# Opening of a two-layer decoder trunk: order of the first loads, engine of two copies and two additions, place of one sum

**Profiler page.** How to read it: one execution, slowest core, us unless ns; L and a number is a source line. 1 busy time by engine, 2 the same in 40 slices (tenths; PEclk the granted TensorE clock), 3 DMA queues, 4 the chain that set the end, 5 groups by cost and what they waited for, 6 DMA issues and landing times.

```text
span 1256.1 us, 17138 instructions
## 1 busy us (share of the span) xinstructions
PE 1218.0 (97%) x5374; PEld 853.5 (68%) x5374; DVE 1082.0 (86%) x1310; ACT 837.4 (67%) x1095; POOL 51.6 (4%) x71
## 2 busy tenths in 40 slices
PE   6999989999989999999999999999999999999997
PEld 2445767777767776776776776776776776776765
DVE  4677898788889878998998998998998998998997
ACT  3125544444455758777777777777777777777875
POOL 1102100000000101000000000000000000000000
PEclk9999999999999999999999999999999999999999
DMA  9998858898859447999999999999999999999980
GB/s 351 356 386 284 268 180 300 291 317 289 316 202 336 140 167 278 381 387 356 384 388 350 384 388 346 385 388 345 385 389 345 386 389 346 386 388 345 399 307 33
DMA packets 196238, 409.59 MB, mean 326 GB/s; under 512 B 6708, under 2 KB 45628, under 8 KB 195940
## 3 DMA queue, kind: packets, MB, share of 16 engines
q1 hardware_dynamic: 192100, 393.82, 86.0%
q0 software_dynamic: 4096, 15.25, 3.7%
HBM read 401.70 MB, written 7.34 MB: 326 GB/s over the span
## 4 chain that ended last, share of the span: by engine, by line
PE 81%; DVE 10%; issue 3%; ACT 3%; DMA 1%; SPq 1%; DVEq 0%; ACTq 0%
PE bank L2032 21%; PE bank L2033 21%; PE bank L2034 21%; PE bank L2193 5%; PE bank L2039 3%; PE bank L2043 2%; DVE w_lo L1340 2%; PE bank L2040 2%; DVE more_lo L1340 2%; DVE ada_acc L1392 2%; DMA raw<-in_w_ada 1%; PE bank L2527 1%; ACT w_hi L857 1%; PE bank L2070 1%; ACT more_hi L857 1%
## 5 line engine op out<-in xcount | busy, mean ns | idle before, releaser
L1340 DVE TENSOR_TENSOR w_lo<-raw,w_hi 128x1024 fp32r<-128x1024 f32 x366 | 441.8, 1227 | 59.0 <-ACT w_hi L857 56.8
L857 ACT ACTIVATE w_hi<-raw 128x1024 fp32r<-128x1024 f32 x366 | 383.4, 1058 | 129.4 <-PE bank L2034 113.9
L1340 DVE TENSOR_TENSOR more_lo<-raw,more_hi 128x1024 fp32r<-128x1024 f32 x264 | 315.2, 1220 | 13.8 <-ACT more_hi L857 13.3
L857 ACT ACTIVATE more_hi<-raw 128x1024 fp32r<-128x1024 f32 x264 | 276.4, 1061 | 59.9 <-PE bank L2034 59.8
L2032 PE MATMUL bank<-w_hi,hgT_hi 128*96 128x512 f32 x352 | 140.2, 398 | 0.3 <-DVE w_lo L1340 0.3
L2033 PE MATMUL bank<-w_hi,hgT_lo 128*96 128x512 f32 x352 | 139.1, 395 | 0.0
L2034 PE MATMUL bank<-w_lo,hgT_hi 128*96 128x512 f32 x352 | 138.0, 392 | 0.0
L1392 DVE SCALAR_TENSOR_TENSOR ada_acc<-raw,silu_c,ada_acc 128x512 f32<-128x512 f32 x152 | 114.8, 755 | 18.0 <-DMA raw<-in_w_ada 11.1
L2032 PE MATMUL bank<-more_hi,hgT_hi 128*96 128x512 f32 x320 | 127.2, 397 | 1.2 <-DVE more_lo L1340 1.2
L2033 PE MATMUL bank<-more_hi,hgT_lo 128*96 128x512 f32 x320 | 126.3, 395 | 0.0
L2034 PE MATMUL bank<-more_lo,hgT_hi 128*96 128x512 f32 x320 | 125.4, 392 | 0.0
(11 more groups left out here) (334 smaller groups left out, 1749.6 us busy)
## 6 DMA issues: line engine op xcount, KB each, us to landing
raw<-in_moe_w_gate SPq DMA_DIRECT2D x88, 1024.0 KB, 8.6
raw<-in_moe_w_up SPq DMA_DIRECT2D x88, 1024.0 KB, 8.9
raw<-in_moe_w_down SPq DMA_DIRECT2D x88, 1024.0 KB, 9.6
raw<-in_w_ada SPq DMA_DIRECT2D x48, 1024.0 KB, 11.0
raw<-in_w_in SPq DMA_DIRECT2D x20, 1024.0 KB, 11.6
raw<-in_ffn_w_gate SPq DMA_DIRECT2D x11, 1024.0 KB, 5.4
raw<-in_ffn_w_up SPq DMA_DIRECT2D x11, 1024.0 KB, 8.0
raw<-in_ffn_w_down SPq DMA_DIRECT2D x11, 1024.0 KB, 11.1
```

Source lines behind the costliest of these rows:

```text
L857: act.activation(like(hi_of(s)), src, ACT.Copy).then_inc(hi_done, 1)
L1340: dve.tensor_tensor(like(lo_of(s)), src, like(hi_of(s).bitcast(F32)), ALU.subtract).then_inc(split_done, 1)
```

**Timings so far.**

| | before |
|---|---|
| time, median of 3 (lowest to highest) | 1258.56 us (1258.34 to 1259.27) |
| span of the profiled execution | 1256.1 us |
| PE busy | 1218.0 us (97%) |
| DVE busy | 1082.0 us (86%) |
| ACT busy | 837.4 us (67%) |
| POOL busy | 51.6 us (4%) |
| DMA, mean over the span | 326 GB/s, 409.59 MB |
| granted TensorE clock, all 40 slices | 9 (90% or more) |

**Computes.**

```python
sc = jax.nn.silu(c)
for l in range(DEPTH):                                  # DEPTH = 2, x is 256 x 1024
    mod = sc @ w_ada[l] + b_ada[l]                      # 1024 -> 6 x 1024
    sh1, sc1, g1, sh2, sc2, g2 = [m[:, None, :] for m in jnp.split(mod, N_MOD, axis=-1)]
    h = rmsnorm(x, norm1_g[l]) * (1.0 + sc1) + sh1
    z = h @ w_in[l]                                     # 1024 -> 2560
    ...                                                 # gMLP heads and differential attention on z
    x = x + g1 * y
    h = rmsnorm(x, norm2_g[l]) * (1.0 + sc2) + sh2
    ...                                                 # dense SwiGLU (layer 0), top-2-of-8 experts (layer 1)
    x = x + g2 * f
return rmsnorm(x, final_g)
```

**Modification.** The load of `c` is issued behind the first adaLN chunk instead of ahead of it. GpSimd no longer adds shifts in the first norm; VectorE adds both of a half, after both quarters are scaled, and GpSimd only waits for the first scaled quarter before it issues its loads. ScalarE copies both tiles of the turned left half, VectorE keeps the second tile of the right half. The closing product of each of the first four adaLN blocks is a function of its own; the fourth is placed between the two tiles of projection piece 0, and the waits on the turned halves are per tile. The transposes of the right half move between the two tiles of piece 1.

```diff
--- before.py
+++ after.py
@@ -648,8 +648,6 @@
 
         @blk.sync
         def _(sp):
-            sp.dma_start(c_rows[:, :], t["c"][0].rearrange("(k p) -> k p", p=P)).then_inc(first_in, 16)
-
             for n, c in enumerate(STREAM):
 
                 if n >= RING:
@@ -666,6 +664,7 @@
                 sp.dma_start(raw[:, slot, :].rearrange("p (k n) -> p k n", n=src.shape[2]), src)\
                   .then_inc(chunk_in[slot], 16)
                 if n == 0:
+                    sp.dma_start(c_rows[:, :], t["c"][0].rearrange("(k p) -> k p", p=P)).then_inc(first_in, 16)
                     sp.wait_ge(pool_step, 3)
                     sp.dma_start(b_rows[0:DEPTH * MOD_BLOCKS, :], t["b_ada"].rearrange("l (j n) -> (l j) n", n=CB))\
                       .then_inc(rows_in, 16)
@@ -734,14 +733,6 @@
                 pool.wait_ge(gain_used, 2 * i)
                 broadcast(gain[:, :], gains[i], gain_in)
 
-            def shift_h(i, dst, piece, quarters=(0, 2)):
-
-                for n in quarters:
-                    a, half = BY_HALF[n]
-                    pool.wait_ge(h_scaled, 4 * i + n + 1)
-                    cols = slice(CB * half, CB * half + CB)
-                    pool.tensor_tensor(dst[:, a, cols], dst[:, a, cols], mod[:, piece, cols], ALU.add).then_inc(h_done, 1)
-
             def load_mixer(layer):
 
                 pool.dma_start(ws_raw[:, :, :], t["gmlp_ws"][layer].rearrange("g a b -> a g b")).then_inc(mixer_in, 16)
@@ -769,11 +760,10 @@
                     pool.tensor_tensor(va, va, vgain[:, :], ALU.mult).then_inc(v_step2, 1)
 
             pool.wait_ge(consts, 4)
-            shift_h(0, h_tok, SH1, (0,))
+            pool.wait_ge(h_scaled, 1)
             load_mixer(0)
             for i, name in enumerate(("lam_q1", "lam_k1", "lam_q2", "lam_k2")):
                 broadcast(lam_rows[:, i, :, :], t[name].rearrange("l n -> (l n)"), lam_in)
-            shift_h(0, h_tok, SH1, (2,))
             load_gain(1)
             load_vgain(0)
             v_squares(0)
@@ -960,6 +950,10 @@
                 act.wait_ge(tr_mm, 4 * i + 2 * half + 1)
                 act.activation(hT[:, 4 * half:4 * half + 4, 0:P],
                                tr_bank(i, half, 0)[:, :].rearrange("p (k n) -> p k n", k=4), ACT.Copy).then_inc(tr_hi, 2)
+                if half == 0:
+                    act.wait_ge(tr_mm, 4 * i + 2)
+                    act.activation(hT[:, 0:4, P:2 * P],
+                                   tr_bank(i, 0, 1)[:, :].rearrange("p (k n) -> p k n", k=4), ACT.Copy).then_inc(tr_lo, 2)
 
             act.wait_ge(pool_step, 3)
             then(act.activation(scratch[:, :], eps_col[:, :], ACT.Silu))
@@ -1418,8 +1412,10 @@
                                              in1=by, op0=ALU.mult, op1=ALU.mult)\
                        .then_inc(out_ready if a_piece is None else h_scaled, 1)
                     if b_piece is not None and n % 2:
-                        dve.wait_ge(h_scaled, 4 * i + n + 1)
-                        dve.tensor_tensor(dst[:, a, cols], dst[:, a, cols], mod[:, b_piece, cols], ALU.add).then_inc(h_own, 1)
+                        for m in (n - 1, n):
+                            dve.wait_ge(h_scaled, 4 * i + m + 1)
+                            row = dst[:, order[m][0], cols]
+                            dve.tensor_tensor(row, row, mod[:, b_piece, cols], ALU.add).then_inc((h_done, h_own)[m % 2], 1)
 
             def tile_lo(i, a, half):
 
@@ -1504,7 +1500,6 @@
                 if n == 2:
                     dve.wait_ge(ada_out, 2)
                     norm(0, SC1, SH1, h_tok, range(2))
-            transposed(0, 0)
             modulation_out()
             dve.wait_ge(consts, 4)
             for layer in range(DEPTH):
@@ -2056,9 +2051,12 @@
                     last = pe.matmul(dst, silu_b[:, half, q, :], raw[:, n % RING, CB * q:CB * q + CB],
                                      start=(half == 0 and q == 0), stop=False)
                 last.then_inc(start_read, 1)
-                if half == 1:
-                    pe.wait_ge(split_done, taken(n, 1))
-                    pe.matmul(dst, ones_r[:, :].bitcast(F32), ada_acc[:, i % 2, :], start=False, stop=True).then_inc(ada_mm, 1)
+
+            def first_sum(i):
+
+                pe.wait_ge(split_done, taken(WHERE[("ada", *ADA[i], 1)], 1))
+                pe.matmul(bank[7 - i % 2][:, :], ones_r[:, :].bitcast(F32), ada_acc[:, i % 2, :], start=False, stop=True)\
+                  .then_inc(ada_mm, 1)
 
             def ada_sum():
 
@@ -2115,6 +2113,8 @@
                     if (n, half) == (3, 1):
                         h_transposes(0, 0, 0)
                     ada_first(n, half)
+                if n < 3:
+                    first_sum(n)
             for layer in range(DEPTH):
                 if layer:
                     ada_sum()
@@ -2230,12 +2230,6 @@
                         ada_sum()
                     if layer and piece == 7:
                         ada_sum()
-                    if layer == 0:
-                        if piece in (0, 2):
-                            pe.wait_ge(tr_hi, 2 + sub)
-                            pe.wait_ge(tr_lo, 2 + sub)
-                        if piece == 1:
-                            h_transposes(0, 0, 1)
                     if piece == 3:
                         mixer_turned()
                     if piece == 5:
@@ -2279,6 +2273,12 @@
                         for a in range(NT):
                             if sub == 0:
                                 bank_free(t, a)
+                            if piece in (0, 2):
+                                pe.wait_ge((tr_hi, tr_lo)[a], 2 + sub)
+                            if (piece, a) == (0, 1):
+                                first_sum(3)
+                            if (piece, a) == (1, 1):
+                                h_transposes(0, 0, 1)
                             for kk in range(2):
                                 if piece == 19 and a == 1:
                                     (head_values(3) if kk == 0 else heads_turned(0))
```

**Outcome.** The edit hardly moved the run time (+0.32%).

| | before | after |
|---|---|---|
| time, median of 6 | 1258.45 us (1258.07 to 1259.27) | 1262.89 us (1261.57 to 1263.69) |
| span of the profiled execution | 1256.1 us | 1260.4 us |

The ratio after to before is 1.0032, 95% interval 1.0022 to 1.0042: 4.4 us slower.

What follows compares the result with a forecast made beforehand. The prediction took the weight stream to bound the first 45 us. It listed 1.8 us at the projection's start, 0.7 behind its first piece and about 0.5 kept from the third on, and forecast 1258.0 us (1256.3 to 1259.5).

Steps and rivals of the forecast that it cites:

- The projection starts 1.8 us sooner: Start of the input projection, at 35.46 us before: about 1.8 us sooner without the last sum and VectorE's copy ahead.
- 0.7 us of this are left behind the first piece: Behind projection piece 0: the sum is only moved between its tiles, so the engines keep only the copy, 0.7 us.
- The right half's two shifts: First norm, on VectorE: shifts run one after the other, costing little since GpSimd's addition took 1.70 us.
- The third piece is bounded by the landing of its chunk: Projection piece 2: it needs the right half of its weight chunk, read as landing at its first weight load, 43.53 us.
- c behind the first weight chunk: Start of the weight stream: loading c later moves the stream ahead by one issue slot, put at 0.5 us.
- The earlier GpSimd loads: Weight stream: the next gain row may pass ahead of piece 2's chunk and take back most of 0.5 us.
- The rest is compute: Chain behind the projection: compute that carries the gain unchanged, about 0.5 us kept from the third piece on.
- strongest way to the other side: Projection's chunks held back by earlier GpSimd loads, later waits line up worse: about 1261.5 us; slower by over 0.2% had 0.05.

**Why the prediction was wrong.**

The prediction was no change, 1258.0 us (1256.3 to 1259.5). The kernel became slower by 4.4 us, ratio 1.0032 (1.0022 to 1.0042).

**The main cause** is a side effect of taking the two additions off GpSimd. In the kernel before, these additions held back GpSimd's own loads, which stand behind them in its program. Without them it issues the mixer's weights at 28.71 us instead of 29.23 and the next gain row (512 KB) at 34.32 us instead of 38.54, into a weight stream that was already full. From 28 to 42 us GpSimd's queue then moved 1.32 MB instead of 0.86, and SyncE's weight stream 3.24 MB instead of 3.51. The chunk that the third piece of the input projection (256 rows of its weights) needs then lands at 44.95 us instead of by 43.56. With the loads put back to about their old times and all else of the change kept, the stream moved 3.46 MB, the piece started at 43.55 us, and the kernel took 1259.65 us against 1259.07 for the one before, ratio 1.0005 (0.9995 to 1.0014). The gain row alone is enough: in the unchanged kernel, with nothing but that load issued early, the chunk came at 46.24 us and the ratio was 1.0019 (1.0009 to 1.0029). It is probably not all: with it alone held back to 38.04 us in the changed kernel the chunk still came at 45.04 us, ratio 1.0019 too. What is left there is the mixer's loads, 0.7 us earlier than in the kernel before, and the gain row, still 0.5 us earlier; no run moved the mixer's loads alone. The Trainium skill says in "DMA: Bandwidth & Descriptors", section "Issuing engines are not separate DMA queues", that loads issued by different engines run on the same DMA engines and interleave. The traces agree: the chunk came 2.7 us later when nothing but one load of another queue was issued earlier.

**The second term, which the prediction did not have, is the clock.** TensorE reached the third piece sooner (at 41.66 us instead of 43.44), the chunk came later, and between them lay 3.29 us of idle time. The granted clock then fell from 1.00 to 0.50, and the third piece, which took 3.67 us before, took 6.56 us. With 14 unused products in that gap the clock stayed at 1.00 and the piece took 3.70 us, and the ratio went down to 1.0016 (1.0007 to 1.0026). Of the profile's 4.28 us, 1.39 are the later chunk and 2.89 the clock. The Trainium skill describes this in "TensorE: Matmul & The Clock Gate", section "HAM oscillation — how this bites in real kernels": a wait for a load lets the clock drop, so that the next stretch of products starts slow. The windows of this trace agree, with 0.50 from 45 to 48 us.

Step by step:

- *The projection starts 1.8 us sooner, without the last sum (1.12 us) and VectorE's copy (0.69 us) ahead of it.* Right in kind and small in size: 2.67 us (32.79 against 35.46 us). The sum's own wait for VectorE, 0.78 us, went too; with the 1.12 us and the 0.56 us between the sum and the projection it makes 2.46 of the 2.67.
- *0.7 us of this are left behind the first piece.* About 1.8 us were left at the end of the second one (41.66 against 43.44 us), but this only made the idle gap longer.
- *The right half's two shifts, one after the other on VectorE, cost little.* Right: scaling and shifting the right half ended at 39.08 us, against 39.15 before. VectorE's one addition had taken 1.64 us beside GpSimd's; its two now take 1.29 us together.
- *The third piece is bounded by the landing of its chunk, near 43.5 us.* Right: with the loads at their old times TensorE came 1.95 us early and still started that piece at 43.55 us. The early start can give nothing there.
- *c behind the first weight chunk moves the stream 0.5 us ahead.* Not seen: the first product on the third chunk starts at 16.52 us against 16.36 before. The products on the first chunk now wait for c, which is there at 6.55 us; that delay is absorbed in the next wait for the stream.
- *The earlier GpSimd loads take most of this 0.5 us back, about 0.5 us is kept.* This is the step that failed. The mechanism was named and mis-sized: the loads held the chunk back by 1.39 us beyond the old start, where they were to take part of 0.5. The prediction had the same mechanism as its strongest way to the other side, at about 1261.5 us, and gave 0.05 to a slowdown of over 0.2%; that case came, and the clock, which stands in neither, added 2.89 us to it.
- *The rest is compute and carries the difference unchanged.* Right from the third piece's end on: 4.27 us at the mixer's transposes behind it and 4.3 us in the span. Wrong for the third piece itself, since a longer wait changed its clock.

What stays open: why a load of 512 KB delays the chunk by 2.7 us, when the stream around it moves some 386 GB/s, at which 512 KB take about 1.4 us (worked out from the two). Part of it is scatter: with the loads in the order of the changed kernel the chunk came at 44.95, 46.13 and 47.02 us in three traces. Between 35 and 39 us of the kernel after the DMA engines were counted as busy (share 1.13) and moved 212 GB/s (259 GB/s before). In the kernel before, too, they moved only 111 to 309 GB/s from 34.5 to 40.5 us, while the busy share, from which the prediction took the stream to run without a gap, stood at nine tenths or more in three of these four slices: the share does not show that a stream is slowed. SyncE needed 7.15 us to issue one chunk at that time (4.44 us in the kernel before), but also 6.41 us for one with the loads put back, when the awaited chunk was on time, so a long issue alone does not mark the delay. It was not the 4 KB load in 4-byte pieces: with it made contiguous the dip, the late chunk (46.13 us) and the ratio (1.0029) stayed. Which of the 16 DMA engines held the chunk back is not shown.

**What to carry to other kernels.**

Before work is taken off an engine that also issues loads, look at which loads stand behind that work: it may be the only thing that keeps them out of a full stream, and then a wait has to take its place. Where an engine's early arrival only lengthens its wait for a chunk, nothing is gained, and on TensorE the gap can cost more than its length, since the products behind it run at half clock for a while.

**What the runs showed of the hardware that was not expected.**

- The length of the gap alone did not tell whether the clock falls: after 1.95 us of idle time behind the projection's float32 products it fell to 0.50 and the third piece took 5.40 us, while after 2.28 us of idle time behind 14 filler products that piece took 3.70 us, as at the full clock. A gap of 4.31 us cost less (5.40 us for the piece) than one of 3.29 us (6.56 us). Behind the gap of 1.95 us the piece started at 43.55 us, and the clock was still 1.00 from 44.0 to 44.5 us and 0.50 from 45.0 to 45.5 us.
- Moving a single 512 KB load of GpSimd 3.8 us earlier (34.72 against 38.54 us) delayed a chunk of SyncE's queue by 2.7 us (46.24 against 43.56 us) and stretched the issue of one later chunk to 7.58 us, from 4.44, in one trace of each.
- VectorE was slower while GpSimd added: scaling one quarter (128x512, float32) took 1.86 us beside GpSimd's addition and 0.75 us where GpSimd did not add, and VectorE's own addition 1.64 us against 0.69.
